# RWKV scan: one block-diagonal 128x128 stationary for the two heads of a pair, in four of five levels

## The edit

For the first four levels POOL writes the masked scores of a pair as 128x128: the scores of head 0 in rows 0 to 63 and columns 0 to 63, those of head 1 in rows 64 to 127 and columns 64 to 127, zeros elsewhere. The zeros come from a mask of that shape, a new input that is loaded in the phase ahead of the scan. Each write has 512 elements per partition in place of 256. The product with `ti` is then four matmuls of 128x128 stationary by 64 moving columns, in place of eight of 64x64. The last level and the product with `td` stay.

```diff
+def level_masks(masks):
+
+    out = np.zeros((P, 2, len(LEVELS) - 1, 2, C), np.float32)
+    for h in range(2):
+        out[h * C:(h + 1) * C, :, :, h] = masks[h * C:(h + 1) * C, :, M_OFF:M_OFF + len(LEVELS) - 1]
+    return out
...
         sp.dma_start(b.masks[:], a["rwkv_masks"]).then_inc(masks_in, 16)
-        sp.wait_ge(masks_in, 16)
+        sp.dma_start(b.level_masks[:], a["level_masks"]).then_inc(masks_in, 16)
+        sp.wait_ge(masks_in, 32)
...
-        lm = each("lm", [P, len(LEVELS), PAIRS, C])
+        lm_both = each("lm_both", [P, len(LEVELS) - 1, PAIRS, 2, C])
+        lm_last = each("lm_last", [P, PAIRS, C])
...
                         act_s[g].wait(g_, i, "lt")
-                        level_s[g].mark(g_.tensor_tensor(lm[g][:, n], lt[g][:],
-                                                         mask(1 - lanes[g][i].z, M_OFF + n, [P, PAIRS, C]), ALU.mult))
+                        z = 1 - lanes[g][i].z
+                        if n < last:
+                            shape = [P, PAIRS, 2, C]
+                            m = g_.tensor_tensor(lm_both[g][:, n], lt[g][:].unsqueeze(2).to_broadcast(shape),
+                                                 b.level_masks[:, z, n].unsqueeze(1).to_broadcast(shape), ALU.mult)
+                        else:
+                            m = g_.tensor_tensor(lm_last[g][:], lt[g][:], mask(z, M_OFF + n, [P, PAIRS, C]), ALU.mult)
+                        level_s[g].mark(m)
...
+            def each_pair(g, k, half, stationary, moving):
+
+                for m in range(PAIRS):
+                    mm = pe.matmul(psw[g][k][:, half, m * C:(m + 1) * C], stationary[:, m].rearrange("p h x -> p (h x)"),
+                                   moving[:, m, :], start=True, stop=True)
+                return mm
...
-                        mm = pe.matmul(psw[g][1][q, 0, m * C + c.start:m * C + c.stop], lm[g][p, last, m, d], ti[g][p, m, c],
+                        mm = pe.matmul(psw[g][1][q, 0, m * C + c.start:m * C + c.stop], lm_last[g][p, m, d], ti[g][p, m, c],
...
-                    pe_s[g].mark(each_head(g, 1, 0, lm[g][:, n], ti[g]) if n < last else last_off(i, g))
+                    pe_s[g].mark(each_pair(g, 1, 0, lm_both[g][:, n], ti[g]) if n < last else last_off(i, g))
```

More of the change, by code:

```diff
@@ L2759, in build_program @@
             b.masks = sm("rwkv_masks", [P, 2, N_MASKS, C])
+            b.level_masks = sm("level_masks", [P, 2, len(LEVELS) - 1, 2, C])
             b.kk = sm("kk", [P, PAIRS, TC])
@@ L2875, in laid_out @@
         "final_g": np.tile(final_g, (TO, 1)),
-        "rwkv_masks": rwkv_masks(), "unit": np.tile(np.eye(C, dtype=np.float32), (2, 1)),
+        "rwkv_masks": rwkv_masks(), "level_masks": level_masks(rwkv_masks()), "unit": np.tile(np.eye(C, dtype=np.float32), (2, 1)),
         "block_ones": np.kron(np.eye(2, dtype=np.float32), np.ones((C, C), np.float32)),
```

## The program it belongs to

```python
def step(S, inp):
    k_t, v_t, w_t, kk_t, a_t = inp[:5]
    s_kk = jnp.einsum("...vk,...k->...v", S, kk_t)
    S = S * w_t[..., None, :] - s_kk[..., :, None] * (kk_t * a_t)[..., None, :] + v_t[..., :, None] * k_t[..., None, :]
    if need_out:
        return S, jnp.einsum("...vk,...k->...v", S, inp[5])
    return S, None

S, out = lax.scan(step, S0, xs)     # 8 heads of 64 channels, two directions
```

## The kernel as it stood

| | |
|---|---|
| median of three runs | 1024.01 us (1023.42 to 1027.32) |
| profiled execution: its time | 1018.24 us |
| its span on the slowest core, core 3 | 1016.5 us |
| spans of all cores | 998.8 to 1016.5 us |
| TensorE (matmul) busy | 713.5 us, 6694 instructions |
| TensorE weight loads busy | 426.3 us, 6694 instructions |
| VectorE busy | 517.1 us |
| ScalarE busy | 260.8 us |
| POOL busy | 346.7 us, 370 instructions |
| granted TensorE clock, mean over the core | 0.836 of full speed |

### Its profile

One profiled execution on the slowest core, in us unless ns is written; L12 is line 12 of the kernel. 1 busy time (PEld: TensorE's weight loads), 2 busy tenths in 40 slices (PEclk: granted clock), 3 DMA queues, 4 the chain that ended last, 5 costly groups with the idle time before them and its releaser, 6 DMA issues. The chain is left out here.

```text
span 1016.5 us, 16486 instructions; the slowest of 8 cores (998.8 to 1016.5 us)
## 1 busy us (share of the span) xinstructions
PE 713.5 (70%) x6694; PEld 426.3 (42%) x6694; DVE 517.1 (51%) x1054; ACT 260.8 (26%) x579; POOL 346.7 (34%) x370
## 2 busy tenths in 40 slices
PE   5869877587989956477777867867864086565664
PEld 2258665363453333366666656655322021111111
DVE  1496677426524568755456545532235953433343
ACT  1543331112203467232233222313221110001111
POOL 0214543100001333634444314411001578776630
PEclk9879988797979987578888567765877599999898
DMA  8954655325103600000000000004971899999992
GB/s 241 307 166 145 207 180 193 104 83 181 41 1 125 199 32 0 1 3 3 3 3 3 3 2 3 2 2 137 329 260 35 285 319 324 324 324 330 313 329 84
DMA packets 38297, 142.89 MB, mean 141 GB/s; under 512 B 6536, under 2 KB 8072, under 8 KB 35280
## 3 DMA queue, kind: packets, MB, share of 16 engines
q1 hardware_dynamic: 19792, 74.74, 22.6%
q0 software_dynamic: 18432, 67.12, 20.2%
HBM read 141.57 MB, written 0.26 MB: 140 GB/s over the span
## 5 line engine op out<-in xcount | busy, mean ns | idle before, releaser
L2682 PE MATMUL ps_y<-v_rows,weighted_token_of 128*64 128x512 f32 x256 | 127.2, 630 | 103.7 <-DMA v_rows<-in_v,slot_expert 62.1
L2637 DVE SCALAR_TENSOR_TENSOR u_rows<-u_rows,h_rows 128x1024 f32<-128x1024 f32 x64 | 78.0, 1228 | 103.6 <-DMA u_rows<-in_u,slot_expert 103.3
L2682 PEld LDWEIGHTS ps_y<-v_rows,weighted_token_of 128*64 128x64 f32 x256 | 32.2, 143 | 198.2 <-issue 149.3
L1212 POOL TENSOR_TENSOR lm<-lt,rwkv_masks 128x256 f32<-128x256 f32 x85 | 58.9, 726 | 141.0 <-ACT lt L1241 140.8
L2628 POOL DMA_INDIRECT u_rows<-in_u,slot_expert x64 | 65.9, 1030 | 92.7 <-DVE slot_expert L2570 66.2
L2628 POOL DMA_INDIRECT v_rows<-in_v,slot_expert x64 | 74.1, 1157 | 37.0 <-PE ps_y L2682 27.5
L631 DVE SCALAR_TENSOR_TENSOR vM<-vM,silu_x 128x1024 f32<-128x1024 f32 x32 | 51.5, 1624 | 31.6 <-DMA vM<-in_ada_rows 31.4
L1289 PE MATMUL ps_rs<-ti,lm 64*64 64x64 f32 x1088 | 50.8, 241 | 19.2 <-issue 14.2
L1253 ACT ACTIVATE xd<-ps_rs 128x256 f32<-128x256 f32 x85 | 32.5, 384 | 104.1 <-PE ps_rs L1289 79.5
L299 POOL TENSOR_TENSOR win_lo<-win_ring,win_hi 128x1024 fp32r<-128x1024 f32 x9 | 23.6, 2624 | 97.8 <-ACT win_hi L342 97.8
L1523 DVE TENSOR_TENSOR ti<-ti,ps_rs 128x256 f32<-128x256 f32 x68 | 27.3, 402 | 55.6 <-PE ps_rs L1289 55.5
(11 more groups left out here) (485 smaller groups left out, 1493.7 us busy)
## 6 DMA issues: line engine op xcount, KB each, us to landing
vM<-in_ada_rows SPq DMA_DIRECT2D x32, 512.0 KB, 4.6
wide_ring<-in_w_wide SPq DMA_DIRECT2D x8, 2048.0 KB, 17.2
gate_w<-in_w_wide SPq DMA_DIRECT2D x10, 1024.0 KB, 5.1
win_ring<-in_w_rw SPq DMA_DIRECT2D x14, 512.0 KB, 5.6
fX<-in_ada_w SPq DMA_DIRECT2D x2, 2048.0 KB, 14.6
x_slots<-in_x_slots SPq DMA_DIRECT2D x1, 2048.0 KB, 17.9
h_f<-in_ada_w SPq DMA_DIRECT2D x1, 2048.0 KB, 24.5
ada_row<-in_ada_rows SPq DMA_DIRECT2D x4, 512.0 KB, 20.7
```

What stands on the lines that cost most here:

```text
L1212: level_s[g].mark(g_.tensor_tensor(lm[g][:, n], lt[g][:], mask(1 - lanes[g][i].z, M_OFF + n, [P, PAIRS, C]), ALU.mult))
L2637: v.scalar_tensor_tensor(out=u[:, s % RU], in0=u[:, s % RU], scalar=1.0, in1=b.h2_rows[:], op0=ALU.mult, op1=ALU.mult, accum_out=dots[:, s ...
L2682: mm = pe.matmul(ps_y[k][0:TO, :], lhs[:, s // GROUP % 2, s % GROUP], vv[:, s % RV, k * (D // 2):(k + 1) * (D // 2)], start=(s == 0), stop ...
```

## Expected

TensorE and the handovers to ScalarE and VectorE, not POOL, bound the scan. Products -1.8 us, fewer instructions about -3 us, new loads about +1 us: sum -4 us, so 1020 us, range 1006 to 1035.

## Timing with the edit

Change in run time: +3.0%.

| | before | after |
|---|---|---|
| median | 1023.71 us (four runs) | 1055.95 us (four runs) |
| ratio to before | | 1.0296, 95% interval 1.0204 to 1.0388 |
| profiled execution: its time | 1018.24 us | 1057.7 us |
| span of its slowest core | 1016.5 us | 1055.9 us (core 0) |
| the scan, first masked score to last small product, mean of 8 cores | 264.5 us | 301.3 us |

What follows compares the result with a forecast made beforehand.

Steps and rivals of the forecast that it cites:

- the product's term: TensorE's changed product in the scan's level loop: 0.05 us saved per product in the mean, 36 times, -1.8 us.
- The strongest case against it: Scan: full-height loads can't overlap earlier matmuls, 0.3 us per product, or POOL's write sets the pace; about 1034 us; slower 0.29.
- POOL stays just ahead: Scan levels: both lanes need 2.7 us of POOL per level against TensorE's 2.9 us, so POOL doesn't set the pace.
- TensorE's idle time without a releaser: Scan gaps of 15.5 us in 14 waits, read as instruction supply; a fifth fewer instructions saves about 3 us.

## Looking back

### Why the prediction was wrong

The forecast was 1020 us, range 1006 to 1035; measured were 1056 us, 3% slower.

**The main cause.** The products with the block-diagonal 128x128 stationary cost TensorE more than the twice as many 64x64 products that they replace. At the high clock level one instruction with its 128-column load takes 114 ns, so a product takes 8 x 114 = 0.91 us; two 64x64 instructions of the old shape take about 60 ns, since loads and matmuls of the two halves of the array overlap. A level of the inverse, both lanes, went from 2.52 to 3.18 us; 36 levels (nine turns of four), all at the high clock, would make 24 us. Against that stands that TensorE's idle time for which the profile shows no releaser was 7.5 us shorter. On top, the granted clock of the scan fell from 0.755 to 0.698, and at the low level the new instructions start 213 ns apart. With the moving operand streamed twice, an instruction has the same pace of 112 or 213 ns at the two clock levels and a level of the inverse takes about as long (3.23 us), but the clock was 0.781 and the scan 282.7 us. So of the scan's 36.8 us more (264.5 to 301.3), 18.6 go with the lower clock, and a second pair of runs gave 18.0 us between the change and the doubled stream. The other 18.2 are left at the higher clock: some 6 us of them were there with POOL's wide writes and the old products (270.4 us at 0.744), and some 12 are the product's pace. As 0.781 is above the clock of the kernel before and of that with the wide writes, the pace is worth more than 12 us at an unchanged clock. Pace and clock both came with the 128-column loads: with the old products, or with the stationaries cut to 64 columns over all rows, POOL's wide writes kept, the scan's clock was 0.744 and 0.76 and the kernel took 1024.2 and 1025.9 us.

**The step that failed: the product's term.** The forecast took 80 ns for a load of 128 columns, twice the 40 ns of busy time per 64-column load, and so found old and new product equal, 0.05 us saved in the mean. But the 40 ns came from loads that run side by side in two halves of the array: with the same 64x64 instructions ordered so that neighbours share a half, they start 58 ns apart in place of 30. A single load of all columns has no neighbour to share the time with. The trace before had a price for the right shape in the same stage, the loads of the 128x128 transposes (group by shape, 421 to 692 us, kernel before):

```profile
L1295 PEld LDWEIGHTS ps_rs<-ident,ks 128*128 128x128 f32 x34 | 4.2, 175 | 1.8 <-issue 0.3
```

4.2 / 34 = 124 ns a load, eight of them 0.99 us, against 16 x 40 ns = 0.65 us: the sign was to be read there. Measured were 1.27 us of busy time for the product over both clock levels, and 0.91 us at the high one, against the forecast's 0.7.

The Trainium skill, TensorE: Matmul & The Clock Gate, section LDWEIGHTS (loading the stationary operand), gives a load's time in ns as its columns over 1.2, whatever the number of rows, by which 128 columns would take an estimated 107 ns. At the high clock level the trace agrees, with 112 to 114 ns for an instruction; at the low one it does not, where the same 16 instructions took 3.65 us in place of 1.99. That rows don't count agrees too: with stationaries of 128 rows by 64 columns an instruction took 30 ns, as with those of 64 rows. The estimated 53 ns for 64 columns is near the 58 ns of neighbours in the same half, and the 30 ns then need two loads at a time.

**The strongest case against it named the wrong reason.** It said that full-height loads can't overlap the matmuls ahead of them, at 0.3 us a product, 1034 us. Doubling the moving columns left the pace at 112 ns from the second or third instruction on, where load and matmul in turn would have added an estimated 54 ns for the 64 columns more (512 took 429 ns); and full-height stationaries of 64 columns brought the kernel back to 1025.9 us in one run, beside 1018.8 us for the kernel before on that chip. It is the width. The case also counted one product per level, where TensorE became the loop's bound and both lanes' products count.

The same page of the Trainium skill, section Part 3: Packing small matmuls — row/col tiling, says that a load overlaps matmuls in flight only where the row groups differ. The run with 128x64 stationaries speaks against it for neighbours in different column halves: all rows are shared, and an instruction took 30 ns, as for neighbours in different row halves.

**What the forecast left out: the clock.** It gave the granted clock no term. In the slowest core's profile it lay at 0.56 to 0.57 for 60 us in the scan, near the 1.2 GHz level, in which TensorE was busy for 56.7 us.

**Where it held.** POOL stays just ahead: TensorE waited 0.3 us for its masked scores in the changed scan of the slowest core, and a write took 1.28 us (forecast 1.36). With the wide writes and the old 64x64 products the kernel took 1024.2 us, ratio 1.0013 (0.9989 to 1.0037), though the scan was some 6 us longer in the mean of the cores. TensorE's idle time without a releaser became shorter with fewer instructions, from 41.2 to 33.7 us in the scan, more than the 3 us forecast; with the old number of instructions and wide writes it was 41.9 us. But that the number is the cause is not shown: with the old number, ordered so that neighbours share a half and each takes longer, it was 36.5 us in the mean of the cores, so slower products shorten it too. That it is instruction supply was only argued.

**What stays open.** Why the chip granted a lower clock to the change than to the same kernel with the doubled stream was not settled; the runs show only that it did, twice. The split of the scan's loss rests on one or two profiled executions of each kernel, and on the kernels of a pair being alike in all else. By which wait the wide writes lengthen the scan is not known. And that the 112 ns are the load and nothing beside it is argued from what they did not depend on: the columns streamed, the rows, and the zeros. No run had a matmul of the full width without a load of its own, so a fixed price of that pair would look the same.

### What to carry to other kernels

Price a product of a new shape from rows of that very shape in the same stage, not by scaling busy time per instruction: loads that overlap in parts of the array look cheaper than they are. Merging two small float32 products into one full-width block-diagonal one halves the instructions but gives up that overlap; with 64 moving columns to a load, here the load sets the pace. Where a loop runs on two lanes, ask also when an engine's own sum passes the loop's latency: from there on every lane's cost counts.

### What the runs showed of the hardware

- A float32 matmul instruction with its load of 128 columns started 112 ns after the one before it at the high clock level and 213 ns at the low one, with 64 and with 128 moving columns alike: streaming twice as much was free.
- The same 64x64 instructions took about 30 ns each at the high level when neighbours used different halves of the array, and 58 ns within one half (48 ns in the mean of that kernel's products).
- The kernel that streamed more was granted more clock, 0.781 and 0.771 in the scan against 0.698 and 0.696, and was faster by 16 to 20 us in its median.
